# A first projection cut into tile-by-tile pieces, and the compressed branch's values product in two rounded passes over 128 rows

### Which function is being tuned?

```python
h = rmsnorm(x, norm_attn[layer])
proj = h @ w_in[layer]                      # its first two panels: k and v of the compressed branch
...
kc = compress_blocks(k_c, *cmp_k)
vc = compress_blocks(v_c, *cmp_v)           # 31 compressed tokens, 2 groups, 64 columns
s_c = (jnp.einsum('btgjd,bcgd->bgjtc', qg, kc) * scale + bias_c).astype(jnp.float32)
p_c = jax.nn.softmax(jnp.where(valid_c, s_c, NEG), axis=-1) * valid_c
o_cmp = jnp.einsum('bgjtc,bcgd->btgjd', p_c, vc)
...
o = gts[..., 0:1] * o_cmp + gts[..., 1:2] * o_sel + gts[..., 2:3] * o_win
```

### What was edited?

In the first part, a new input holds panels 0 and 1 tile by tile: for each of the eight input tiles one transfer brings both panels' 128x128 pieces (two runs of 512 bytes in each partition). They alternate with the input tiles on SyncE's queue; tiles 0 and 1 go out from ScalarE's. ScalarE rounds a pair of pieces and then the input tile, VectorE makes both low parts, TensorE takes six matmuls for each tile over both banks, and the filler matmuls ahead fall from 10 to 9. The three memsets that VectorE did at the start go to GpSimd, and one 2 MB weight of the compression (w1v) is loaded behind panels 4 and 5.

In the second part, the compressed probabilities are split into a rounded and a low part, written to DRAM, and read back for each head pair as 128 rows (two groups by two parts). The compressed values are split too and laid out with zeros between the groups, so that each pair takes two matmuls with rounded operands over 128 rows and 128 columns.

```diff
 N_PLAIN = P_FF2 + 32
 N_SEVEN = 1 + 4 * 3
 NPANEL = P_FF + 64
-X_EARLY = 6
-WARM = 10
+WARM = 9
 
 GM_IN_ATT = 12
 GM_SB = 4
...
         gate = place("gate", [P, RT, H, 3])
         sq_odd = [place(f"sq_odd{p}", [P, T], F32R, at=at) for p, at in enumerate((None, tmp_at, tmp_at + 2048))]
         kc = place("kc", [P, G, 2, 32], F32R)
-        vc = place("vc", [P, G, DH])
+        vc_h = place("vc_h", [P, G, DH], F32R)
         maskT = place("maskT", [P, 2, P], F32R)
         nmin = place("nmin", [P, 4])
         rsum = place("rsum", [P, 4])
         rec = place("rec", [P, 4])
         at_pct = top[0]
-        pct = place("pct", [P, G, T])
+        pct = place("pct", [P, T], F32R)
+        vc_l = place("vc_l", [P, G, DH], F32R)
+        top[0] = at_pct + 4096
         at_odd = top[0]
         sq_lo = [sq_l, place("sq_l_odd", [P, PAIRS, T], F32R)]
 
         ckv = place("ckv", [P, 2, T], at=at_pct)
         xs = place("xs", [P, KT, T], at=at_gm)
         x2 = [place(f"x2{i}", [P, G, T], at=at_gm + 4096 * i) for i in range(2)]
+        pct_parts = place("pct_parts", [P, 2, G, T], F32R, at=at_gm)
         bm = [place(f"bm{i}", [P, CI, G * 32], at=at_gm + 8192 + 4096 * i) for i in range(2)]
         oneh = place("oneh", [BUCKETS + 1, 2 * T], at=at_gm + 16384)
         vec = place("vec", [H, 2 * T], at=at_gm + 20480)
...
                     panel(p)
 
 
-            def half_panel(i, landed):
-                sp.dma_start(wraw[0][:, 4 * i:4 * i + 4], panels[0].rearrange("p (k m) -> p k m", k=8)[:, 4 * i:4 * i + 4]).then_inc(landed, 16)
-
             def input_tile(k):
                 sp.dma_start(xs[:, k, :], xT[k]).then_inc(x_in[k], 16)
 
-            input_tile(0)
-            half_panel(0, first_in)
-            half_panel(1, w_in[0])
-            input_tile(3)
-            input_tile(5)
-            panel(1)
-            input_tile(7)
+            def first_panels_tile(k):
+
+                sp.dma_start(wraw_pair[:, :, k], first[k].rearrange("p (o m) -> p o m", o=2)).then_inc(pair_in[k], 16)
+
+            first_panels_tile(0)
+            first_panels_tile(1)
+            for k in range(2, KT - 1):
+                input_tile(k)
+                first_panels_tile(k)
+            input_tile(KT - 1)
+            for o in range(2):
+                sp.dma_start(wraw[o][:, KT - 1], first[KT - 1][:, P * o:P * o + P]).then_inc(w_in[o], 16)
             panel(2)
             panel(3)
             sp.dma_start(gns[:], w_gn).then_inc(gn_in, 16)
...
             sp.dma_start(w2k[:, :, 0, :], w2[0]).then_inc(cmp_in, 16)
             sp.dma_start(w2k[:, :, 1, :], w2[0]).then_inc(cmp_in, 16)
             sp.dma_start(w2v[:], w2[1]).then_inc(cmp_in, 16)
-            for i in range(2):
-                sp.dma_start(w1s[i][:], w1[i]).then_inc(cmp_in, 16)
+            sp.dma_start(w1s[0][:], w1[0]).then_inc(cmp_in, 16)
             sp.dma_start(cstb[:], cst[:, 0:2 * P + 2 * T]).then_inc(cst_in, 16)
             sp.dma_start(tables[:], cst[:, 3 * P + 2 * T:]).then_inc(cst_in, 16)
             panel(RING)
             panel(RING + 1)
+            sp.dma_start(w1s[1][:], w1[1]).then_inc(cmp_in, 16)
             token_pairs(sp, 1)
             for p in range(RING + 2, P_SV):
                 panel(p)
...
             for p in range(P_SQK, P_SQK + RING):
                 sp.wait_ge(w_used, p - 2 * RING + 1)
                 sp.dma_start(wraw[p % RING][:], panels[p].rearrange("p (k m) -> p k m", k=8)).then_inc(w_in[p % RING], 16)
+            def stacked_cmp_probs(p):
+
+                if p:
+                    sp.wait_ge(pct_used, p)
+                else:
+                    sp.wait_ge(pct_out, 16)
+                for n in range(4):
+                    g, part = divmod(n, 2)
+                    sp.dma_start(pct[32 * n:32 * n + 32].bitcast(F32), pct_dram[32 * p:32 * p + 32, part, T * g:T * g + T]).then_inc(pct_in, 16)
+
             panel_loop(P_SQK + RING, P_GM + GM_SB + 4)
+            stacked_cmp_probs(0)
             for q in range(PAIRS):
 
                 if q == 2:
                     panel(P_GM + GM_SB + 4)
                 stick_pv_done(sp, H - 1 if q >= 2 else H - 3)
                 sp.dma_start(hank[:, q], bass.AP(vf.tensor, 3 * P + 2 * T * q, [[1, P], [HG * 2 * T, G], [1, T]])).then_inc(hank_in[q], 16)
-            panel_loop(P_GM + GM_SB + 5, P_UP + RING)
+            for p in range(P_GM + GM_SB + 5, P_UP + RING):
+                if p in (P_GM + 11, P_GM + 14, P_UP):
+                    stacked_cmp_probs((P_GM + 11, P_GM + 14, P_UP).index(p) + 1)
+                panel(p)
             sparse_pv_done(sp, 4 * PAIRS - 1)
             for n in range(RING):
                 sp.dma_start(x_res[:, 2 * n:2 * n + 2], xT[2 * n:2 * n + 2].rearrange("k p t -> p k t")).then_inc(xres_in, 16)
...
                 ins.then_inc(w_lo, 1)
 
 
-            for got, done, half in ((first_hi, first_lo, slice(0, 4)), (w_hi, w_lo, slice(4, 8))):
-                pool.wait_ge(got, 1)
-                nc.gpsimd.tensor_tensor(wlo[:, 0, half], wraw[0][:, half], whi[:, 0, half].bitcast(F32), ALU.subtract).then_inc(done, 1)
+            for g in range(G):
+                nc.gpsimd.memset(kn_l[g][GROUP[1 - g]].bitcast(F32), 0.0).then_inc(zero_done, 1)
+                pool.wait_ge(zero_done, g + 1)
+            nc.gpsimd.memset(sq_lo[1][GROUP[0]].bitcast(F32), 0.0).then_inc(zero_done, 1)
+            pool.wait_ge(zero_done, G + 1)
             for p in range(RING, P_SV):
                 low(p)
             for c in range(RING):
...
 
             exp_and_ln()
             act.dma_start(nrm[:], norms).then_inc(small_in, 16)
-            for k in (1, 2, 4, 6):
+            for k in (0, 1):
                 act.dma_start(xs[:, k, :], xT[k]).then_inc(x_in[k], 16)
 
             def split(p):
...
                 if half == 1:
                     ins.then_inc(w_hi, 1)
 
-            def first_half(i, landed, done):
-                act.wait_ge(landed, 16)
-                A(whi[:, 0, 4 * i:4 * i + 4], wraw[0][:, 4 * i:4 * i + 4], ACT.Copy).then_inc(done, 1)
-
             act.wait_ge(small_in, 16)
             for k in range(KT):
-                if k == 3:
-                    first_half(1, w_in[0], w_hi)
-                if k == X_EARLY:
-                    split(1)
+                if k < KT - 1:
+                    act.wait_ge(pair_in[k], 16)
+                    A(whi[:, 0:2, k], wraw_pair[:, :, k], ACT.Copy).then_inc(pair_hi, 1)
+                else:
+                    act.wait_ge(w_in[0], 16)
+                    act.wait_ge(w_in[1], 16)
+                    A(whi[:, 0:2, k], wraw_pair[:, :, k], ACT.Copy).then_inc(w_hi, 2)
                 act.wait_ge(x_in[k], 16)
                 A(hh[:, k], xs[:, k], ACT.Copy, scale=nrm[:, 0, k:k + 1]).then_inc(h_hi, 1)
-                if k == 0:
-                    first_half(0, first_in, first_hi)
             for c in range(2):
                 act.wait_ge(w_in[P_V + c], 16)
                 A(vw_h[:, :, P * c:P * c + P], wraw[P_V + c][:], ACT.Copy).then_inc(w_hi, 1)
...
                 A(sq_h[GROUP[1], p], sq_h[GROUP[0], p], ACT.Copy).then_inc(q_twice, 1)
 
 
+            def cmp_probs_high(r):
+
+                ps = result(act, ("ct", r))
+                A(pct_parts[:, 0, :, P * r:P * r + P], ps[:, 0:2 * P].rearrange("p (g t) -> p g t", g=G), ACT.Copy).then_inc(ct_hi, 1)
+
             for i in range(8):
                 p, qk = divmod(i, 2)
                 if qk:
...
                     queries_twice(p - 1)
                 if i in (1, 4):
                     cmp_exp(2 + i // 4)
+                if i in (1, 3, 4, 6):
+                    cmp_probs_high((1, 3, 4, 6).index(i))
                 split(P_SQK + i + RING)
 
+
+            for r in range(RT):
+                stored(act, ("ct", r))
+            act.dma_start(pct_dram, pct_parts[:].bitcast(F32).rearrange("p a g t -> p a (g t)")).then_inc(pct_out, 16)
 
             def stick_weights(h):
 
...
             dve.wait_ge(set_done, 1)
             V.tensor_copy(ones_r[:], ones[:]).then_inc(set_done, 1)
 
-            for g in range(G):
-                V.memset(kn_l[g][GROUP[1 - g]].bitcast(F32), 0.0).then_inc(zero_done, 1)
-            V.memset(sq_lo[1][GROUP[0]].bitcast(F32), 0.0).then_inc(zero_done, 1)
-
             dve.wait_ge(small_in, 16)
             for k in range(KT):
+                if k < KT - 1:
+                    dve.wait_ge(pair_hi, k + 1)
+                else:
+                    dve.wait_ge(w_hi, 2)
+                ins = V.tensor_tensor(wlo[:, 0:2, k], wraw_pair[:, :, k], whi[:, 0:2, k].bitcast(F32), ALU.subtract)
+                if k < KT - 1:
+                    ins.then_inc(pair_lo, 1)
+                else:
+                    ins.then_inc(w_lo, 2)
                 dve.wait_ge(h_hi, k + 1)
                 V.scalar_tensor_tensor(out=hl[:, k], in0=xs[:, k], scalar=nrm[:, 0, k:k + 1], in1=hh[:, k].bitcast(F32),
                                        op0=ALU.mult, op1=ALU.subtract).then_inc(h_lo, 1)
```

(131 more changed lines are left out.)

### What does the profiler show before the change?

How to read it: one execution, slowest core, us unless ns; L and a number is a source line. 1 busy time by engine, 2 the same in 40 slices (tenths; PEclk the granted TensorE clock), 3 DMA queues, 4 the chain that set the end, 5 groups by cost and what they waited for, 6 DMA issues and landing times.

```text
span 774.5 us, 11305 instructions
## 1 busy us (share of the span) xinstructions
PE 762.7 (98%) x3958; PEld 630.0 (81%) x3958; DVE 510.6 (66%) x1047; ACT 396.1 (51%) x742; POOL 276.8 (36%) x358
## 2 busy tenths in 40 slices
PE   8999999999999999999999999999999999999996
PEld 6878888888877787778888888888888888888895
DVE  8456557787757676635444888778777777876334
ACT  6333324688956566565245665444444444443421
POOL 2265524511113332246556443333333322233630
PEclk9999999999999999999999999999999999999999
DMA  9843013210150111134332333332223333332213
GB/s 345 316 146 146 1 58 105 83 55 28 35 157 28 55 41 43 41 105 156 108 108 82 109 108 110 110 96 94 87 89 98 110 108 109 110 109 83 98 39 109
DMA packets 26004, 77.78 MB, mean 100 GB/s; under 512 B 3710, under 2 KB 6966, under 8 KB 25695
## 3 DMA queue, kind: packets, MB, share of 16 engines
q1 hardware_dynamic: 23868, 74.72, 28.6%
q10 hardware_dynamic: 2083, 2.37, 1.0%
HBM read 73.90 MB, written 2.13 MB: 98 GB/s over the span
## 4 chain that ended last, share of the span: by engine, by line
PE 89%; DVE 4%; ACT 2%; DMA 2%; issue 1%; POOL 1%; DVEq 0%; SPq 0%; ACTq 0%
PE bank L1600 29%; PE bank L2016 20%; PE bank L1988 11%; PE bank L1990 5%; PE bank L1922 2%; DMA wraw<-in_panels 2%; PE bank L1904 2%; PE bank L1836 2%; PE bank L1956 2%; PE bank L1960 2%; PE bank L1961 2%; PE bank L1881 2%; PE bank L1854 1%; PE bank L1612 1%; PE bank L1613 1%
## 5 line engine op out<-in xcount | busy, mean ns | idle before, releaser
L661 POOL TENSOR_TENSOR wlo<-wraw,whi 128x256 fp32r<-128x256 f32 x336 | 260.7, 807 | 458.1 <-ACT whi L702 375.3
L702 ACT ACTIVATE whi<-wraw 128x1024 fp32r<-128x1024 f32 x75 | 78.5, 1054 | 25.8 <-PE bank L2016 16.0
L1600 PE MATMUL bank<-hh,wlo 128*128 128x512 f32 x304 | 81.0, 396 | 1.3 <-POOL wlo L661 0.6
L1600 PE MATMUL bank<-hl,whi 128*128 128x512 f32 x304 | 80.6, 392 | 0.0
L1600 PE MATMUL bank<-hh,whi 128*128 128x512 f32 x304 | 79.6, 391 | 0.0
L1600 PEld LDWEIGHTS bank<-hh,wlo 128*128 128x128 f32 x304 | 55.4, 188 | 13.6 <-issue 1.2
L1600 PEld LDWEIGHTS bank<-hh,whi 128*128 128x128 f32 x304 | 56.6, 188 | 11.7
L1600 PEld LDWEIGHTS bank<-hl,whi 128*128 128x128 f32 x304 | 56.4, 188 | 11.7 <-issue 0.2
L2016 PE MATMUL bank<-r_l,whi 128*128 128x512 f32 x224 | 57.9, 390 | 0.0
L2016 PE MATMUL bank<-r_h,wlo 128*128 128x512 f32 x224 | 56.3, 392 | 0.0
L2016 PE MATMUL bank<-r_h,whi 128*128 128x512 f32 x224 | 55.7, 389 | 0.0
(11 more groups left out here) (316 smaller groups left out, 1639.7 us busy)
## 6 DMA issues: line engine op xcount, KB each, us to landing
wraw<-in_panels SPq DMA_DIRECT2D x100, 512.0 KB, 3.3
land<-in_panels SPq DMA_DIRECT2D x13, 512.0 KB, 4.1
w1k<-in_w SPq DMA_DIRECT2D x1, 2048.0 KB, 10.2
w1v<-in_w SPq DMA_DIRECT2D x1, 2048.0 KB, 16.2
svraw<-in_panels SPq DMA_DIRECT2D x4, 512.0 KB, 5.4
hank<-bias_by_distance SPq DMA_DIRECT2D x4, 512.0 KB, 6.3
x_res<-in_xT SPq DMA_DIRECT2D x4, 512.0 KB, 4.3
out_dram<-x_res SPq DMA_DIRECT2D x12, 128.0 KB, 1.8
```

Source lines behind the costliest of these rows:

```text
L661: ins = nc.gpsimd.tensor_tensor(wlo[:, s, k:k + 2], wraw[s][:, k:k + 2], whi[:, s, k:k + 2].bitcast(F32), ALU.subtract)
L702: A(whi[:, s], wraw[s][:], ACT.Copy).then_inc(w_hi, 1)
L1600: ins = M(b[:, cols], lhs, (xl if a == 1 else xh)[:, row + k, cols], start=(m == 0), stop=(m == 23))
```

### How long did it take before?

| What | Before |
|---|---|
| time, median of 3 (lowest to highest) | 777.85 us (776.78 to 779.47) |
| span of the profiled execution | 774.5 us |
| TensorE matmul busy | 762.7 us (98%) |
| VectorE, ScalarE, GpSimd busy | 510.6, 396.1, 276.8 us |
| chain that ended last, TensorE's share | 89% |
| granted TensorE clock, every slice | full (nine tenths or more) |
| HBM read, written | 73.90, 2.13 MB |

### What was expected?

TensorE, busy for 98% of the span, was taken to bound the kernel. From 777.85 us, 2.2 in sparse attention and 1.0 at the start came off, giving 774.7; it said 774.9, range 772.6 to 778.2.

### Did it help?

New time over old: 1.0031, so close to no change.

The change made the kernel slower: 779.22 us as the median of 20 runs (776.07 to 782.84) beside 777.10 us for the kernel before on the same chip (20 runs, 775.82 to 779.53). The medians differ by 2.1 us; the ratio is 1.0031, with a 95% interval of 1.0022 to 1.0039, about 2.4 us. The profiled executions have spans of 777.0 and 774.5 us, so the trace shows the same 2.5 us.

A forecast was written before the change was run, and what follows sets the result against it.

The forecast's parts named there:

- Float32 products replaced by rounded ones: Sparse attention: two rounded 512-column matmuls (0.45 us) replace a head pair's two float32 products (1.00 us); four pairs save 2.2 us.
- the stacked probabilities are there long before they are wanted: Sparse attention: stacking the probabilities by DMA finishes long before use; each later piece waits only for the pair before.
- If the small pieces land as fast as the halves did: Start: condition for the likely gain of about 1 us together, with up to 2.0 us of stalls in panels 0 and 1.
- The squares as the limit: Start: product with ones needs VectorE's sums of squares (done 24.76); that chain moves only 0.5 to 1 us, so TensorE waits.
- The forecast's own way to a slower kernel: Start: 512-byte runs land last input tile and panels 2, 3 some 5 us later; about 780.5 us; slower overall 0.11.
- Panel 4's wait: Start: the 0.62 us wait ahead of panel 4 goes, as the 2 MB weight no longer precedes its transfer.

### Why was the prediction wrong?

**The outcome and its main cause.** The forecast was 774.9 us, with a range up to 778.2; the kernel took 779.22 beside 777.10 before (the forecast's base of 777.85, a median of three runs, was 0.75 us above that). The main cause is the start: the finer pieces made the next two panels, 2 and 3, late, and what stands behind them on in-order engines made the product with ones 2.4 us late and panel 4 1.6. With the new start alone the kernel took 778.50 us (ratio to before 1.0024). With both parts and the split of those panels taken from other data that had landed already, the kernel took 777.04 us (ratio to before 1.0002) and panel 4 started at 33.90 in place of 36.19. The gain that was to pay for everything, 2.1 us in the sparse attention, was spent ahead of time: the second part costs 2.2 us where its probabilities are split. With that part alone the kernel took 777.58 us, a ratio of 1.0009.

**Float32 products replaced by rounded ones: right.** The forecast of 4 x 0.55 = 2.2 us stands: the delay fell by 0.5 us at each pair, 2.1 us together. The forecast that the stacked probabilities are there long before they are wanted stands too: TensorE waited at none of these products.

**The price of preparing the rounded operands: left out.** The forecast priced the products saved and the transfers, and left out the split: ScalarE's four copies, and VectorE's subtraction, which replaces a copy of the same 0.42 us but has to wait for ScalarE. ScalarE's program put two of those copies behind the queries' copies of about 2 us, and VectorE, which TensorE was already awaiting by 0.54 us in the kernel before, waited 0.93 and 0.99. With two of the copies moved ahead of that work, both waits went and the loss there fell from 2.2 to 0.9 us.

**"If the small pieces land as fast as the halves did": the step that failed.** The pieces and input tiles need fifteen issues on SyncE, most of them of 0.54 to 0.60 us, before the queue reaches panels 2 and 3 (seven before), which were issued at 9.86 us in place of 4.34. ScalarE's split of them started 3.3 and 3.6 us later (2.6 and 2.4 us later than in another kernel with the old start, so executions differ here). The place on the queue is one cause: with three tiles issued by ScalarE instead, the split started 1.54 and 1.24 us earlier. The rate of the DMA engines is another: they were busy throughout from 5 to 13 us in both kernels, but moved 353 GB/s in place of 405. From 1 to 13 us they moved 3.5 MB in place of 4.2, and the missing 0.7 MB is some 1.7 us at 405 GB/s, as an estimate. The packets are a part of that: those of 512 bytes took 27 ns each in the trace between 5 and 13 us, those of 2,048 bytes 84 in the median and 92 in the mean, so that the same bytes cost 1.2 to 1.3 times the engines' time. For the 1 MB of pieces (2,048 packets on 16 engines) that is 3.5 us in place of 2.7 to 3.0. The Trainium skill, DMA: Bandwidth & Descriptors, section Specifications, puts the least transfer for line rate at 512 bytes. These runs are at that size, and the measured 19 bytes per ns beside 22 to 24 shows a part of the rate still missing, so the measurement decides here. No run changed the packets alone, so how the 3.3 to 3.6 us divide between the two causes stays open.

**The squares as the limit: right in kind, wrong in direction; with the step above, this is where the sum failed.** The forecast had seen that the product with ones waits for the sums of squares, and let that chain move earlier by 0.5 to 1 us "from the last input tile". In the program the squares start behind the split of panels 2 and 3, on ScalarE and on VectorE. The chain moved 2.7 us later: the sums were done at 27.46 us in place of 24.76. The forecast's own way to a slower kernel named this mechanism, but blamed the 512-byte runs alone, not the issues, and gave it 5 us.

**Panel 4's wait: right.** With the 2 MB weight behind it the 0.62 us went, even where panel 4 came 0.70 us earlier than before, in the kernel that split other data in place of panels 2 and 3.

**What the trace of one execution doesn't settle.** A wait of 0.8 us in the MLP, worth 1.0 us of the 2.6 in the profiled execution of the kernel after, also stood in that of the kernel with two copies moved ahead and in that of the kernel with the small loads held back until panel 3 had landed. In the other four kernels with part or all of the change it was 0.2, as before. It follows a late panel transfer; why it comes in some was not tried.

### What carries over to other kernels?

A finer first load is paid on the issuing queue, and here in the rate of the DMA engines too: count the issues ahead of the next large transfer at their measured 0.5 to 0.6 us, and ask which in-order engine will stand still for that transfer. A saving in one stage has to be set against the stage that prepares its operands, and a new hand-over from one engine to another is priced by where it stands in the producer's program, not by its own 0.4 us. Where TensorE is busy all the time, a producer that it already awaits by half a microsecond has no room for any new wait.

### What did the runs show of the hardware?

A wait of 1.5 to 2 us was followed in some executions by a lower clock of TensorE, and then cost more than itself. In the kernel with three tiles from ScalarE's queue, TensorE waited 1.89 us ahead of the product with ones, and in the next stretches the granted clock went from full to half, 2.4 to 1.2 GHz (the columns are the busy times of TensorE, its weight loads, VectorE, ScalarE and GpSimd, then the granted clock, the DMA share and GB/s):

```profile
24.00:26.00 2.00, 0.47 (x4) 0.25 (x2) 1.20 (x3) 1.14 (x2) 0.00 (x0) 1.00 1.00 391
26.00:28.00 2.00, 1.64 (x5) 0.45 (x5) 0.45 (x3) 1.30 (x3) 0.00 (x0) 0.74 1.09 453
28.00:30.00 2.00, 2.00 (x10) 2.00 (x10) 1.87 (x3) 2.00 (x3) 0.45 (x1) 0.50 1.08 461
```

There TensorE made 10 matmuls in 2 us where the kernel before made 16. The delay grew from 1.1 to 4.0 us in this stretch. Of five profiled executions with a wait of 1.46 to 1.92 us at the start, there or at the split of panels 2 and 3, the clock fell to half behind it in three; the other two, the kernel after among them, kept the full clock after 1.92 us. So it depends on the run. The mean granted clock of a run was 0.996 or less in 36 of the 69 runs of kernels with the new start, and in 3 of 59 with the old start for which it is on record. In the kernel after it was so in 13 of the 20 runs (median 779.70 us), and 0.997 or more in the other 7 (median 778.15). So, as an estimate, about 1 us of the measured loss is there at the higher clock, and the rest goes with the lower one. The profiled execution, which kept its clock, is the slowest of those 7: it had the extra 1.0 us in the MLP. The lower clock fits the wider spread as well: the runs of the kernel after spread over 6.8 us and those of before over 3.7. No run took the wait away and nothing else, so that the wait brings the fall is not shown. The Trainium skill, TensorE: Matmul & The Clock Gate, part 1 (The HAM clock gate), says that the clock's observation of the engine runs on its own and isn't restarted by the kernel, so that the same kernel meets it differently from run to run. The 13 and 7 runs agree with that, though no run here shows the reason.
